# The gather of the experts' rows adds into the residual in the DMA, in a two-layer decoder trunk

### What is the reference?

```python
h = rms_norm(x, attn_norm_g[l])                 # three gated mixers from h @ w_in
x = x + merged @ w_out[l]
hf = rms_norm(x, ffn_norm_g[l]).reshape(B * S, D)
y = hierarchical_moe(hf, ...)                   # top-1 of 4 groups, top-2 of its 4 experts
x = x + y.reshape(B, S, D)                      # the sum that the change touches
hp = rms_norm(x, ple_norm_g[l])
x = x + jax.nn.sigmoid(hp @ w_ple_gate[l]) * (p[l] @ w_ple[l])
```

### What was edited?

The indirect DMA no longer writes into a ring buffer; it gets `compute_op=ALU.add` and adds each gathered row to the tile of x in SBUF. DVE's add and the ring are gone, and the engines that waited for the add wait for the DMA's semaphore, one for each tile. The gathers wait for nothing but the last stores of `y_s`, and all 16 stand in GpSimd's list ahead of the 16 roots, where before a root stood ahead of each gather from the seventh on.

```diff
@@ combine_pool, combine_dve
             for i in range(3):
                 e.wait_ge(*y_store[(4 * NJ - 1 - i) % 3].at(li, 4 * NJ - 1 - i))
             for t in range(NT):
-                if t >= NY:
-                    norm_root(e, li, 2, t - NY)
-                    e.wait_ge(*x_moe.at(li, t - NY))
-                e.indirect_dma_start(out=yg[t % NY], out_offset=None, in_=y_s, in_offset=bass.IndirectOffsetOnAxis(ap=pos_u[:, t:t + 1], axis=0)).then_inc(*yg_load[t % NY].dma(li, t))
-
-        def combine_dve(e, li, t):
-            e.wait_ge(*yg_load[t % NY].at(li, t))
-            e.tensor_tensor(x_sb[:, t, :], x_sb[:, t, :], yg[t % NY], ALU.add).then_inc(*x_moe.up(li, t))
+                e.indirect_dma_start(out=x_sb[:, t, :], out_offset=None, in_=y_s, in_offset=bass.IndirectOffsetOnAxis(ap=pos_u[:, t:t + 1], axis=0), compute_op=ALU.add).then_inc(*x_moe[t].dma(li))
@@ x_final
             else:
-                e.wait_ge(*x_moe.at(li, t))
+                e.wait_ge(*x_moe[t].at(li))
@@ last_part_dve
             for s_ in range(NT + 3):
-                if s_ < NT:
-                    combine_dve(e, li, s_)
                 if 1 <= s_ <= NT:
                     norm_scale(e, li, 2, s_ - 1)
@@ last_part_pool
-            for t in range(NT - NY, NT):
+            for t in range(NT):
                 norm_root(e, li, 2, t)
```

More of the change, by code:

```diff
@@ L23 @@
 NJ = 7
-NY = 6
 HC = 1036
@@ L229, in emit @@
         SQN = yTf[:, 16576:17600]
-        yg = [yTff[:, 1024 * i:1024 * (i + 1)] for i in range(NY)]
         hTf = hT[:].rearrange("p k s -> p (k s)")
@@ L253, in emit @@
         conv, zero_store, h_scat, hs_load = sig("conv"), sig("zero_store"), sig("h_scat"), [sig("hs_load%d" % i) for i in range(4)]
-        y_store, yg_load = [sig("y_store%d" % i) for i in range(3)], [sig("yg_load%d" % i) for i in range(NY)]
+        y_store, x_moe = [sig("y_store%d" % i) for i in range(3)], [sig("x_moe%d" % i) for i in range(NT)]
         pe_in_load, wp_load = sig("pe_in_load"), sig("wp_load")
@@ L268, in emit @@
         r_mm, r_dve, r_act, r_pool, rank_mm = (sig(n) for n in ("r_mm", "r_dve", "r_act", "r_pool", "rank_mm"))
-        cb_mm, cb_act, eg_mm, eu_mm, eg_act, eu_dve, ea_dve, ed_mm, y_ev, x_moe = (
-            sig(n) for n in ("cb_mm", "cb_act", "eg_mm", "eu_mm", "eg_act", "eu_dve", "ea_dve", "ed_mm", "y_ev", "x_moe"))
+        cb_mm, cb_act, eg_mm, eu_mm, eg_act, eu_dve, ea_dve, ed_mm, y_ev = (
+            sig(n) for n in ("cb_mm", "cb_act", "eg_mm", "eu_mm", "eg_act", "eu_dve", "ea_dve", "ed_mm", "y_ev"))
         hs_tp, hs_copy, ct_mm, ct_act = sig("hs_tp"), sig("hs_copy"), sig("ct_mm"), sig("ct_act")
```

### Where does the old version spend its time?

One profiled execution on the slowest core, in us unless ns is written; L12 is line 12 of the kernel. 1 busy time (PEld: TensorE's weight loads), 2 busy tenths in 40 slices (PEclk: granted clock), 3 DMA queues, 4 the chain that ended last, 5 costly groups with the idle time before them and its releaser, 6 DMA issues.

```text
span 3094.2 us, 52077 instructions; the slowest of 8 cores (3081.6 to 3094.2 us)
## 1 busy us (share of the span) xinstructions
PE 2506.3 (81%) x17655; PEld 1309.2 (42%) x17829; DVE 1543.2 (50%) x2984; ACT 1197.9 (39%) x1673; POOL 878.0 (28%) x1009
## 2 busy tenths in 40 slices
PE   3688878868999569997767888787689993999967
PEld 2355544433444334443334555454334442444433
DVE  3566654464454723333755666434744555233356
ACT  4255556543212422223543555665421123222234
POOL 4244354330101221113433443443211113211131
PEclk9799999988999889998988999998899997999989
DMA  7944444533633176657443344454255333756563
GB/s 164 125 50 65 53 53 52 69 32 57 118 40 36 29 225 217 205 184 180 95 101 52 52 52 53 52 66 73 15 94 91 40 33 71 235 185 219 187 167 123
DMA packets 213358, 310.20 MB, mean 100 GB/s; under 512 B 150880, under 2 KB 159600, under 8 KB 204400
## 3 DMA queue, kind: packets, MB, share of 16 engines
q0 software_dynamic: 177088, 209.17, 38.3%
q1 hardware_dynamic: 36016, 97.70, 9.8%
HBM read 340.57 MB, written 112.38 MB: 146 GB/s over the span
## 4 chain that ended last, share of the span: by engine, by line
PE 59%; DVE 14%; issue 11%; ACT 6%; DMA 5%; POOL 4%; DVEq 1%; ACTq 0%; POOLq 0%; SPq 0%; another core or an unknown queue 0%
PE PSa L1119 9%; PE PSa L648 7%; PE PSa L1392 6%; PE PSa L1397 6%; PE PSa L1414 6%; PE PSa L1124 5%; PE PSa L837 3%; PE PSa L1494 3%; DMA wsl<-w_branch 3%; DVE PR L602 2%; PE PSa L1135 2%; PE PSa L790 2%; PE PSa L844 2%; PE PSa L779 1%; ACT x_sb L813 1%
## 5 line engine op out<-in xcount | busy, mean ns | idle before, releaser
L648 PE MATMUL PSa<-wsl,hT 128*128 128x384 bf16 x2048 | 428.8, 344 | 41.3 <-DVE x_sb L664 17.8
L1119 PE MATMUL PSa<-hT,wsl 128*128 128x512 bf16 x1504 | 366.9, 384 | 17.5 <-DMA wsl<-w_branch 14.0
L1151 ACT ACTIVATE TB<-PSa 128x512 bf16<-128x512 f32 x192 | 114.6, 597 | 452.9 <-PE PSa L1119 445.4
L813 ACT ACTIVATE x_sb<-PSa 128x1024 bf16<-128x1024 f32 x224 | 224.1, 1020 | 137.9 <-PE PSa L790 122.8
L648 PEld LDWEIGHTS PSa<-wsl,hT 128*128 128x128 bf16 x2048 | 183.1, 102 | 194.1 <-issue 119.6
L806 ACT ACTIVATE x_sb<-PSa 128x1024 bf16<-128x1024 f32 x224 | 225.4, 1020 | 83.8 <-PE PSa L779 83.2
L837 PE MATMUL PSa<-x_sb 128*128 128x129 bf16 x2176 | 181.1, 228 | 88.0 <-ACT x_sb L806 44.7
L1439 DVE TENSOR_TENSOR TFa<-TFa,PSa 128x512 f32<-128x512 f32 x112 | 77.0, 688 | 325.8 <-PE PSa L1397 175.8
L1119 PEld LDWEIGHTS PSa<-hT,wsl 128*128 128x128 bf16 x1536 | 151.1, 99 | 203.8 <-issue 28.7
L844 PE MATMUL PSa<-R,x_sb 128*128 128x65 bf16 x2176 | 128.4, 201 | 105.4 <-DVE x_sb L894 51.6
L837 PEld LDWEIGHTS PSa<-x_sb 128*128 128x128 bf16 x2176 | 145.9, 101 | 147.1 <-issue 129.0
(11 more groups left out here) (253 smaller groups left out, 4507.3 us busy)
## 6 DMA issues: line engine op xcount, KB each, us to landing
wgu_s<-moe_w_gu POOLq DMA_DIRECT2D x16, 2048.0 KB, 28.2
wsl<-w_in POOLq DMA_DIRECT2D x96, 256.0 KB, 7.3
y_s<-PR SPq DMA_DIRECT2D x38, 512.0 KB
x_sb<-x SPq DMA_DIRECT2D x8, 2048.0 KB, 10.7
wdn_s<-moe_w_dn POOLq DMA_DIRECT2D x16, 1024.0 KB, 32.7
yT<-h_s SPq DMA_DIRECT2D x56, 259.0 KB
y_s<-yT SPq DMA_DIRECT2D x18, 512.0 KB
x_s<-x_sb SPq DMA_DIRECT2D x4, 2048.0 KB, 7.2
```

The costliest lines, as they stand in the source:

```text
L648: ins = e.matmul(bk[:, 0:384], hT[:, k, tsl(t)], wv[:, k, 0:384], start=(k == 0), stop=(k == 7))
L813: e.activation(P, PSa[:, b0:b0 + 2, :].rearrange("p b c -> p (b c)"), AF.Exp, scale=0.125).then_inc(*e_act.up(li, u, i))
L1119: ins = e.matmul(pb[bg], wv[:, k, :], hT[:, k, qsl(q)], start=(k == 0), stop=(k == 7))
```

### How long did it take before?

| what | us |
|---|---|
| median of 3 runs (lowest, highest) | 3108.68 (3105.92, 3115.26) |
| profiled execution, its own time | 3095.74 |
| its span, slowest of 8 cores (fastest) | 3094.2 (3081.6) |
| PE busy | 2506.3 (81%) |
| DVE busy | 1543.2 (50%) |
| ACT busy | 1197.9 (39%) |
| POOL busy | 878.0 (28%) |

### What happened to the run time?

Change in run time: +1.3%.

| | before | after |
|---|---|---|
| median (us) | 3112.38 | 3151.06 |
| lowest (us) | 3105.92 | 3140.43 |
| ratio, 95% interval | | 1.0127 (1.009 to 1.0164) |
| span of the profiled execution (fastest core) | 3094.2 (3081.6) | 3149.5 (3118.4) |

The changed kernel is slower by 1.27%, which on 3112.4 us is 39.5 us (28 to 51). The table's medians are over five executions of each kernel; the three that stood behind the 3108.68 us above are among those of the kernel before.

The account below looks back on a forecast made before the run. GpSimd's order was taken to set the loop's start, the loop being a chain of unchanged period that gives no delay back. Delays of 10.8 and 11.7 us: 3108.7 + 22.5 = 3131, a little more for TensorE: 3132 us, range 3122 to 3162.

Parts of the forecast that it names:

- this order would start each layer's loop later by the ten further issues: Return of a layer's expert rows: sixteen gathers ahead of the first root start tile 0's norm 10.8 and 11.7 us later.
- the price of an issue: GpSimd's list of gathers: sixteen issues at 1.25 us each, ending at 1461.1 and 2992.8 us in the two layers.
- a case of a dearer issue: GpSimd's accumulating gathers: if an issue costs twice as much, or the transfer rate is worse than allowed, 3155 us or more.
- the loop doesn't wait for the add: Tile loop in both layers: DVE's 1.22 us add lies beside the 4.12 us chain; removing it frees an engine not waited for.
- its only place on the path is ahead of tile 0: Start of each layer's loop: DVE's 1.22 us add is on the path only before the first tile.
- right behind: Kernel before: the first root starts directly after six gather issues, at 1450.34 us in layer 0 and 2981.06 us in layer 1.
- up to 4.12 us of the queues per tile: Accumulating transfers on the DMA queues: each may take up to 4.12 us before the loop waits.
- a little more for a TensorE that idles longer ahead of the loop: First tile's matmuls, already 3.19 us instead of 1.89: longer idling adds a little to the sum of 3131 us.

### Why was the prediction right, and which term was too small?

Starts of the stage in one table (first gather's issue to first root, mean of 8 cores and both layers, us):

| | roots between the gathers | all gathers first |
|---|---|---|
| plain gather onto x (residual left out) | 7.3 | 19.5 |
| accumulating gather | 11.0 | 29.3 |

The kernel before, with plain gathers, roots between and DVE's add, has 8.1. From the first gather to the last tile's copy into `hT` the four of the table take 74.3 and 86.8 us (upper row) and 78.1 and 96.7 us (lower row), the kernel before 76.2.

**The main cause: sixteen issues ahead of the first root.** GpSimd issues the gathers and also makes the small reciprocal root that each tile's norm needs, in the order of its list. The prediction said that this order would start each layer's loop later by the ten further issues. It did. The first root moved from 8.1 to 29.3 us behind the first gather, 21.2 us in each of two layers, 42.4 us in all, and the kernel became 1.27% slower (0.90 to 1.64%), about 39.5 us. The first tile's data was there: its square was done 21.6 us before its root. Putting the roots back between the accumulating gathers brought the start to 11.0 us and the loss to 0.35% (-0.01 to 0.70%). With the first root behind three issues the start was 8.0 us, and two runs took 3096.1 and 3104.6 us beside 3103.1 for the kernel before.

**The sum's size: the price of an issue.** The prediction took 1.25 us for an accumulating issue, the price of a plain one, got 22.5 us on top of 3108.7 and named 3132 us; 3151.06 us were measured, inside its range of 3122 to 3162. The mis-sized term is the issue: 1.85 us with its pause, 0.6 us more, 9.8 us over sixteen of them in each layer. With the add left out of the DMA and the order kept, the issue was back at 1.21 to 1.25 us and the start at 19.5 us. With 1.85 us in the prediction's own sum the first root comes 20.4 and 21.3 us later, and the sum is 3108.7 + 41.7 = 3150.4 us. That this meets 3151.06 to 1 us is luck, since the medians of the kernel before alone lie between 3103 and 3112 us; the size of the loss, 39.5 us (28 to 51), agrees. The prediction had a case of a dearer issue, "3155 us or more" at twice the price; it was one and a half times. That case was itself under-priced: sixteen issues of 2.5 us in the same sum give 3171 us, above the stated range. The point to learn is that the unpriced quantity was multiplied by 32, and so deserved a place in the sum and not only in the range. A rough check shows how much hangs on it: with all sixteen ahead, each 0.1 us of an issue is worth 3.2 us of the kernel.

**DVE's add lay beside the loop, but for one tile.** The prediction said that the loop doesn't wait for the add, and that its only place on the path is ahead of tile 0. In the main that was right: 39.1 us of DVE's adds went, and the loop's steady step is 4.12 us in every kernel run here, the one before included. The loop is transpose, ScalarE's copy (1.02 us) and the tile's ten matmuls (1.89 and 0.43 us), each waiting for the one before. But the add had a second place on the path: in the kernel before, GpSimd's root of the fourth tile took 1.35 us instead of 0.56 beside an add, and the step to that tile's copy took 4.52 us, once in each layer on every core. With plain gathers, roots between and no add the start was 7.3 us where it was 8.1, and the stretch from the first gather to the last tile's copy 1.9 us shorter in each layer. That kernel took 0.9976 (0.9951 to 1.0002) of the time before, which leaves open whether there is a gain, and whether it is more than these 3.9 us.

**One reading was imprecise.** The prediction let the first root start "right behind" the six issues in the kernel before. On its slowest core that holds in layer 0, where two of the issues took 1.96 and 1.80 us. In layer 1 the root waited 0.66 us for ScalarE's square, so landing (5.5), add (1.2) and square (1.2) set it there, and not the list. It made no difference of size, since both ended nearly together, but it explains why an issue of 1.85 us costs only 2.9 us with six ahead (11.0 beside 8.1): beside the kernel without the add, whose root does stand right behind its sixth issue (7.3), it is 3.7 us, six times 0.6.

**Transfers.** The prediction left room for up to 4.12 us of the queues per tile. The accumulating gathers ran at about 210 GB/s with the queues full for some 40 us, 2.5 us for each tile, and the last landed 17.6 us after its issue. The plain gathers in the same order, with the queues nearly full in layer 1, ran at about 320 GB/s (slices of 207 to 429), 1.6 us for each tile. So the transfer takes about one and a half times as long, and it was hidden: spread over the loop, its landings went back to 6.0 us at least, 7.5 us in the median. What the transfers would cost in a loop shorter than 2.5 us per tile was not tried.

**Clock.** The prediction expected a little more for a TensorE that idles longer ahead of the loop, "where the first tile's matmuls already take 3.19 us instead of 1.89". In layer 1 TensorE had idled 9.5 us ahead of the first transposes in the kernel before and 30.2 us in the one after. The granted clock over the first tile's matmuls was 0.50 in both, the lower of its two levels (1.2 GHz), and 1.00 (2.4 GHz) in the loop. The 3.19 us are seven records, of which the eighth is missing; from the start of the first tile's copy to the end of its eight matmuls it is 4.7 us in both kernels. From the first copy to the second it was 6.0 us (layer 0) and 6.2 us (layer 1) before and 6.3 us in both layers after, means of 8 cores. So the longer idling cost 0.3 us and 0.1 us, and that only if all of this difference is its doing, which no run shows by itself.

**What stays open.** Why the accumulating issue takes 1.55 us where the plain one takes 0.94 isn't shown by a trace; that it comes with the add alone is, since the two kernels differ in nothing else. The Trainium skill's page "DMA: Bandwidth & Descriptors", section "Anatomy of one DMA — SWDGE (gpsimd) path", calls the generation of descriptors small and variable, and puts most of a DMA's fixed cost into its completion. In the traces here an issue of 0.94 us is indeed the smaller part of the 4.2 us or more until its gather has landed. But it occupies GpSimd, and so sixteen issues in a row, at 0.94 or 1.55 us each and a pause of 0.3, set the start of two stages.

### What carries over to other kernels?

When a transfer issued by GpSimd takes over work of an idle engine, price the issue times its count, and read what stands behind it in GpSimd's list: a tiny operation there (0.8 us of root) can hold a whole loop. Issue only as many gathers ahead as the first consumer's latency covers (three here, first root after 8.0 us; with six it was 11.0, with sixteen 29.3), and put the rest between the consumer's own steps. Taking an engine's work away pays only where the loop waits for that engine; 39.1 us of DVE's adds were worth some 4 us here by the traces.

### What did the runs show of the hardware that I had not expected?

An accumulating indirect gather (128 rows of 4 KB, float32, DRAM into SBUF) took GpSimd 1.54 to 1.70 us to issue in a row where the plain one took 0.93 to 1.01 (between the loop's steps single ones took up to 2.3 us), and the 16 DMA engines carried some 210 GB/s of it.

GpSimd's work stretches beside some of DVE's. In layer 0 of the kernel before, a plain issue that began while DVE added two SBUF tiles took about 1 us more; first DVE's timeline, then GpSimd's (start, us):

```profile
1446.11 1.23 DVE L1470 TENSOR_TENSOR x_sb<-x_sb,yT 128x1024 f32<-128x1024 f32 x1 [9.42 <-DMA yT<-y_s,pos_u]
1448.22 1.23 DVE L1470 TENSOR_TENSOR x_sb<-x_sb,yT 128x1024 f32<-128x1024 f32 x1 [0.88 <-DMA yT<-y_s,pos_u]
...
1444.95 0.94 POOL L1466 DMA_INDIRECT yT<-y_s,pos_u  x1 [0.30 <-issue]
1446.19 1.96 POOL L1466 DMA_INDIRECT yT<-y_s,pos_u  x1 [0.30 <-issue]
1448.45 1.80 POOL L1466 DMA_INDIRECT yT<-y_s,pos_u  x1 [0.30 <-issue]
```

The lengths fit a wait for the add's end: over all 8 cores and both layers, an issue that began while an add ran took what was left of that add and 0.8 to 0.9 us more, so 1.96 us with 1.15 left, 1.80 with 1.00 and 1.28 with 0.46. Those that began just ahead of an add or up to 0.03 us behind its start took 0.93 to 1.02 us and were, but for one, not held. Without the adds no plain issue took over 1.29 us (the kernel with plain gathers and roots between). The Trainium skill's page "SBUF — State Buffer", section "Who interferes with whom", says that a DVE instruction with two SBUF inputs contends with a GpSimd instruction that reads SBUF. The root, which reads SBUF, agrees with it (1.35 us beside an add, 0.56 without). The issue's 1.96 and 1.80 us against 0.94 agree too if the issue reads its row numbers, which lie in SBUF, while it runs; no run here shows which of its accesses is held.
